# A hybrid decoder step: a weight load issued later, and gathered dot products moved behind the adds of the output projection

**Profiler page.** How to read it: one execution, slowest core, us unless ns; L and a number is a source line. 1 busy time by engine, 2 the same in 40 slices (tenths; PEclk the granted TensorE clock), 3 DMA queues, 4 the chain that set the end, 5 groups by cost and what they waited for, 6 DMA issues and landing times.

```text
span 1942.1 us, 26326 instructions
## 1 busy us (share of the span) xinstructions
PE 1772.6 (91%) x8673; PEld 1355.0 (70%) x8673; DVE 1509.4 (78%) x3499; ACT 628.0 (32%) x1094; POOL 613.1 (32%) x454
## 2 busy tenths in 40 slices
PE   6998899878988898999787899999999999999994
PEld 3655584334576645666676668888888888888883
DVE  4125348667847667999986888999999999999987
ACT  1332121322311201124455334333333343334333
POOL 0000001066630165100000124555555555655630
PEclk9999899966755698999888999999999999999997
DMA  7521324299952497434248889999999999999981
GB/s 283 200 90 44 123 110 169 65 314 321 335 174 73 159 334 273 184 118 172 106 166 318 315 300 358 389 382 384 374 392 404 375 389 389 391 379 394 387 296 46
DMA packets 159767, 508.69 MB, mean 262 GB/s; under 512 B 15248, under 2 KB 76224, under 8 KB 138176
## 3 DMA queue, kind: packets, MB, share of 16 engines
q1 hardware_dynamic: 95168, 272.73, 38.3%
q0 software_dynamic: 64512, 234.91, 31.9%
HBM read 474.69 MB, written 31.45 MB: 261 GB/s over the span
## 4 chain that ended last, share of the span: by engine, by line
PE 55%; DVE 24%; DMA 9%; issue 6%; ACT 3%; POOL 2%; DVEq 0%; SPq 0%; ACTq 0%
PE ps L1109 12%; PE ps L1093 11%; PE ps L1039 6%; PE ps L691 6%; DMA lo<-vr,lo 4%; DVE lo L2183 3%; DMA lo<-ur,lo 3%; PE ps L1080 2%; POOL lo L1613 2%; PE ps L1055 2%; PE ps L804 2%; DVE lo L1756 2%; PE ps L777 1%; PE ps L1001 1%; DVE ul L2152 1%
## 5 line engine op out<-in xcount | busy, mean ns | idle before, releaser
L1613 POOL DMA_INDIRECT lo<-ur,lo x224 | 312.7, 1396 | 733.3 <-DVE lo L2119 320.7
L1613 POOL DMA_INDIRECT lo<-vr,lo x224 | 296.8, 1325 | 523.8 <-DVE lo L2191 318.4
L1109 PE MATMUL ps<-vh,hx 128*128 128x512 f32 x768 | 242.7, 397 | 22.9 <-DVE vl L2156 19.0
L1093 PE MATMUL ps<-xh,uh 128*128 128x320 f32 x832 | 258.0, 310 | 0.0
L1093 PE MATMUL ps<-xl,uh 128*128 128x320 f32 x832 | 257.2, 309 | 0.0
L1093 PE MATMUL ps<-xh,ul 128*128 128x320 f32 x832 | 256.9, 309 | 0.0
L1215 ACT ACTIVATE hi<-ps 128x512 f32<-128x512 f32 (+11 forms) x251 | 146.7, 626 | 310.1 <-PE ps L1039 107.5
L1109 PE MATMUL ps<-vl,hx 128*128 128x512 f32 (+1 forms) x768 | 239.8, 394 | 0.0
L2183 DVE SCALAR_TENSOR_TENSOR lo<-lo 128x1024 f32<-128x1024 f32 x168 | 215.2, 1281 | 16.3 <-DMA lo<-vr,lo 5.4
L1109 PEld LDWEIGHTS ps<-vh,hx 128*128 128x128 f32 x768 | 139.7, 190 | 60.1 <-issue 32.6
L2156 DVE TENSOR_TENSOR vl<-hi,vh 128x1024 fp32r<-128x1024 f32 x128 | 156.2, 1220 | 22.1 <-ACT vh L1215 19.2
(11 more groups left out here) (413 smaller groups left out, 2844.3 us busy)
## 6 DMA issues: line engine op xcount, KB each, us to landing
hi<-ev SPq DMA_DIRECT2D x64, 1024.0 KB, 7.4
hi<-wts SPq DMA_DIRECT2D x22, 2048.0 KB, 7.7
hi<-eu SPq DMA_DIRECT2D x38, 1024.0 KB, 10.9
lo<-eu SPq DMA_DIRECT2D x26, 1024.0 KB, 15.1
gates<-hi SPq DMA_DIRECT2D x10, 2048.0 KB, 7.8
hi<-gates SPq DMA_DIRECT2D x30, 640.0 KB, 12.7
lo<-cache SPq DMA_DIRECT2D x64, 144.0 KB
hi<-cache SPq DMA_DIRECT2D x64, 144.0 KB, 4.2
```

Source lines behind the costliest of these rows:

```text
L1093: last = nc.tensor.matmul(ps[:, 6 + p, 0:GW[1]], a[p][:, k * 128:(k + 1) * 128], b[:, k, :], start=(k == 0 and b is xh and a is uh), stop= ...
L1109: last = nc.tensor.matmul(ps[m, 2 * slot(i) + half, :], a, b[p][:, half * 512:(half + 1) * 512], start=(first and n == 0), stop=(final and ...
L1613: nc.gpsimd.indirect_dma_start(ring[n % RING], None, table, bass.IndirectOffsetOnAxis(idxs[:, i, k:k + 1], 0)).then_inc(r_in[n % RING], 16)
```

**Old kernel.**

- Time, median of 3 runs: 1944.84 us (1943.93 to 1948.74)
- Profiled execution: its own time: 1943.93 us
- Its span in the profile: 1942.1 us
- TensorE (PE) busy: 1772.6 us, 91%
- VectorE (DVE) busy: 1509.4 us, 78%
- ScalarE (ACT) busy: 628.0 us, 32%
- GpSimd (POOL) busy: 613.1 us, 32%
- Mean DMA rate: 262 GB/s

**Reference program.**

```python
def mixer_output(o_lat, h_ml, og, w_kvb, mh_norm_g, w_o, dtype):
    ...
    return jnp.einsum('bte,ed->btd', jnp.concatenate([o_mla.astype(dtype), o_ml], axis=-1), w_o)

def peer_block(x, w_pq, sub_keys, expert_u, expert_v):
    n = x.shape[0]
    q = jnp.einsum('nd,de->ne', x, w_pq).reshape(n, PEER_HEADS, 2, PEER_DQ // 2)
    s = jnp.einsum('nhpc,hpkc->nhpk', q, sub_keys).astype(jnp.float32)
    sv, si = lax.top_k(s, PEER_TOPK)
    cand = (sv[:, :, 0, :, None] + sv[:, :, 1, None, :]).reshape(n, PEER_HEADS, PEER_TOPK * PEER_TOPK)
    cv, ci = lax.top_k(cand, PEER_TOPK)
    e1 = jnp.take_along_axis(si[:, :, 0], ci // PEER_TOPK, axis=-1)
    e2 = jnp.take_along_axis(si[:, :, 1], ci % PEER_TOPK, axis=-1)
    experts = e1 * N_KEYS + e2
    g = jax.nn.softmax(cv, axis=-1)
    act = jax.nn.gelu(jnp.einsum('nhkd,nd->nhk', expert_u[experts], x).astype(jnp.float32))
    return jnp.einsum('nhk,nhkd->nd', (g * act).astype(x.dtype), expert_v[experts])

# in reference(), for the prompt and for the samples:
a_p = mixer_output(o_lat, h_ml, og, w_kvb[l], mh_norm_g[l], w_o[l], dt)
hp = layer_norm(DN_ALPHA * hp + a_p, ln1_g[l], ln1_b[l])
hp = layer_norm(DN_ALPHA * hp + peer(hp, w_pq[l], sub_keys[l], expert_u[l], expert_v[l]), ln2_g[l], ln2_b[l])
```

**Change tried.** The load of weight chunk 16 goes from before the stores of the final states to behind them, together with chunks 17 to 21. It now waits for the last attention values, for the last gated mLSTM tile and for the state stores to have landed. In `output` the dot products of each step come after the step's add instead of ahead of its wait, the first add has none ahead of it, and their numbers change: 18 in place of 22 in this stage, 28 in place of 24 in the keys stage, 46 in both.

```diff
@@ -54,8 +54,8 @@
 U_SAMPLE = 8
 U_OLD = 6
 U_TILE = 4
-U_OUT = (9, 6, 6, 1, 0, 0)
-U_KEYS = (20, 3, 1, 0)
+U_OUT = (5, 5, 5, 2, 1)
+U_KEYS = (16, 5, 5, 2)
 U_PRE = U_QUERY + SB * U_SAMPLE + U_OLD + 3 * U_TILE + sum(U_OUT) + sum(U_KEYS)
@@ -539,18 +539,15 @@
             sp.wait_ge(s["out_state"], 32)
             sp.dma_start(hid[:, ST:TI, :], held.rearrange("i p d -> p i d")).then_inc(s["held_io"], 16)
             sp.dma_start(lnv, ln1).then_inc(s["ln1_in"], 16)
-            sp.wait_ge(s["mla_s"], NJ)
-            sp.wait_ge(s["mla_tps"], NJ - 2)
-            sp.wait_ge(s["ml_h"], TI)
-            chunk(16)
             sp.wait_ge(s["cst_done"], TI)
             sp.dma_start(o_c, cst[:, 0:512]).then_inc(s["out_state"], 16)
             sp.dma_start(o_n, cst[:, 512:516]).then_inc(s["out_state"], 16)
             sp.dma_start(o_m.rearrange("(i p) h -> p i h", p=128), mmab[:, :, 1, :]).then_inc(s["out_state"], 16)
             sp.wait_ge(s["mla_o"], NJ)
-            for n in range(17, 22):
+            sp.wait_ge(s["ml_gated"], TI)
+            sp.wait_ge(s["out_state"], 80)
+            for n in range(16, 22):
                 chunk(n)
-            sp.wait_ge(s["out_state"], 80)
 
             table = gates.rearrange("(c e) (b t) -> e c b t", c=NCH, t=CH)
 
@@ -2007,9 +2004,9 @@
                 for m in range(2 * nt):
                     half, i = m // nt, GROUPS[g][m % nt]
                     r = R[i]
-                    if each:
-                        dots(at, at + each[m])
-                        at += each[m]
+                    if m and each:
+                        dots(at, at + each[m - 1])
+                        at += each[m - 1]
                     dve.wait_ge(s["wo_ps"], WB[g] + m + 1)
                     seg = hid[0:r, i, half * 512:(half + 1) * 512]
                     v.scalar_tensor_tensor(seg, seg, ALPHA, ps[0:r, m % 4, :], ALU.mult, ALU.add).then_inc(s["res_done"], 1)
```

**Effect.** New time over old: 1.0074, so slower.

| | before | changed |
|---|---|---|
| Time, median of 5 runs each | 1944.84 us (1940.18 to 1950.66) | 1960.85 us (1955.60 to 1962.72) |
| Ratio, 95% interval | | 1.0074 (1.0055 to 1.0093) |
| Span of the profiled execution | 1942.1 us | 1959.0 us |
| PE / DVE busy | 1772.6 / 1509.4 us | 1776.2 / 1509.6 us |

The account below looks back on a forecast made before the run. TensorE was taken to still set the keys stage's end, narrowly. Plus 2 us of waiting, minus 5 us of lateness, with 0.5 us given back, turned 1944.8 into about 1942.4 us, range 1938.5 to 1948.

Parts of the forecast that it names:

- the largest chance: Whole kernel: a chance of 0.73 for the same time, against 0.14 for faster and 0.13 for slower.
- The chunk lands 2 us too late for TensorE: Start of output projections: weight chunk 16, issued at about 683, lands at 691.3, adding 2 us of TensorE waiting.
- TensorE then runs its six products in 7.0 us each: Second group's output projections: TensorE keeps its 7.0 us each without a pause, the last ending at about 733.3 us.
- VectorE ends 5 us behind TensorE instead of 10.4: Last norm before the expert-query transposes: VectorE ends at about 738.5, removing 5 us of lateness.
- The rival of the prediction: Output projections: VectorE idles until about 698, ring full, gathers come late; 4 to 7 us, about 1950; slower had 0.13.
- The keys stage gives 0.5 us back: Keys stage: four more dots cost 4.6 us of VectorE's slack, TensorE still sets the end narrowly; 0.5 us lost.
- The 16 us of slack: Keys stage: VectorE is busy 74.36 of 90.4 us, so 16 us were taken as free for added dots.
- "Only three" dots among the last norms: End of the output stage: VectorE has only three dots among the last norms, helping it end 5 us behind TensorE.

**Why the prediction was wrong.**

Forecast were 2.4 us less; measured were 14 us more. The size stayed under 2%, which had the largest chance, but the sign was the other and the time lies outside the range of 1938.5 to 1948 us. There are two causes. The main one by the times is that the change leaves VectorE, and with it the gathers, without work while TensorE waits and makes its first product; the other is the late weight chunk. Moving the first nine dots behind the first add, and nothing else, made the kernel 0.97% slower (0.61 to 1.33). Keeping the late load and putting the dots back left it 0.24% slower (0.09 to 0.39); keeping the moved dots and loading the chunk early left it 0.67% slower (0.40 to 0.93). In the traces the two weigh nearly the same: at the transposes that follow the last norm the dots cost 6.0 us and the load 5.4, against 11.9 for both together. Why the times put the load lower is open.

- **The chunk lands 2 us too late for TensorE: too small.** It was taken to go out at 683 us, when the last values product ends, and to land at 691.3. The 8.3 us taken for landing were enough, it took 7.69. But the chunk waits for the state stores to have landed, which is at 685.2, so it lands at 693.04 and TensorE starts at 693.17, 3.8 us late. In the kernel before, the chunk went out at 674.93 ahead of those stores. With the wait for them taken away the chunk was issued at 682.64, took 9.9 us and landed at 692.54, so the wait alone explains little; the rest is shared between the late issue and the stores ahead of it, which no run takes apart.
- **TensorE then runs its six products in 7.0 us each: wrong for the first.** After TensorE had stood idle for 4.75 us, the granted clock was 0.50, that is 1.2 of 2.4 GHz, from 694 to 696 us; before, TensorE had no such gap and 1.00 there. (From 678 to 686 us it was 0.50 in both kernels with TensorE busy, so a low clock does not always stand behind a gap.) The first product took 8.76 us and the six 43.62 instead of 41.95, another 1.7 us. The Trainium skill says in "TensorE: Matmul & The Clock Gate", Part 1, that the array falls to the lower clock after an idle stretch and comes back after sustained work; by that rule, the trace agrees (clock column, third number from the right, changed kernel):

```profile
690.00:692.00 2.00, 0.00 (x0) 0.00 (x0) 0.00 (x0) 0.00 (x0) 0.00 (x0) 1.00 1.07 459
692.00:694.00 2.00, 0.83 (x2) 0.30 (x3) 0.00 (x0) 0.00 (x0) 0.00 (x0) 0.84 1.03 442
694.00:696.00 2.00, 2.00 (x4) 0.58 (x3) 0.00 (x0) 0.00 (x0) 0.00 (x0) 0.50 0.94 401
```

- **VectorE ends 5 us behind TensorE instead of 10.4: the step that failed.** It ended 16.6 us behind, at 753.4 against 736.8. Of the 11.7 us by which the transposes are late, 5.5 are thus TensorE's lateness and 6.2 the greater distance of VectorE. The forecast took the dots ahead of the first add for a load on VectorE that could go; they were work in an otherwise empty stretch. Before the change six dots run from 683 to 690 us, their buffers are refilled from 684.29, and the DMA engines carry 272 GB/s from 698 to 712. In the changed kernel the first refill goes out at 704.16 and the engines move 40 GB/s in that stretch, then 372 with the third chunk among them. The fourth add came at 735.08 in place of 726.81. What paces VectorE here is when the gathers start, and not its own work: with the early load and the same 22 dots, of which only the first nine stood behind the first add, the transposes came 15.8 us late.
- **The rival of the prediction was the right mechanism, at too low a price and chance.** It said that VectorE idles until 698, the ring stays full, and the gathers are fetched beside chunk 18, for 4 to 7 us if the chunk landed at 693. The chunk landed at 693.04, VectorE idled until 702, and the price was 11.7 us at the transposes and 14 in all. The time of this rival, about 1950 us, was left outside the stated range.
- **The keys stage gives 0.5 us back: it cost 2.1.** The 16 us of slack were taken as one sum, but before the change VectorE spent 12.7 of them waiting for gathers, ahead of the first scores. In the changed kernel it waited there 8.1 us with no dots left, while the twelve dots behind the first three blocks of maxima, four before, were on the chain. So TensorE no longer sets the end of this stage: VectorE ends 1.2 us behind it. In five kernels with more dots behind the first block this cost the same 1.1 to 1.2 us. The other 0.9 us are TensorE's own: its first 32 query matmuls took 11.34 us in place of 10.47, at a mean granted clock of 0.78 in place of 0.84.
- **"Only three" dots among the last norms were counted as a gain: they are a loss.** The kernel before has none there. Moved to the keys stage they gave 2.8 us at the transposes, a part of the 6.0 that the dots cost; the time stayed 0.75% above that of the kernel before.

**What to carry to other kernels.**

Work placed ahead of a wait may be what fills it. Before moving such work, look at which queue it feeds: here a dot product frees a buffer, and whether six of them, 7 us of VectorE work, come first decides if the gathers go on at 684 or at 704 us. Count slack stretch by stretch, ahead of the wait that ends last, and not as one sum over a stage. A large load that is ready to go belongs ahead of waits that it doesn't need and of small stores that nobody waits for, and a few us of lateness on TensorE can also cost clock.

**What the runs showed of the hardware that was not expected.**

Issuing one gather takes GpSimd 0.94 us, but the first one after the first add took 5.12 us in the changed kernel and 6.26 with the nine dots moved. VectorE was then in an unbroken run of dots, five from 702.67 to 708.46 us and six from 700.09 to 707.0, and the issue ended shortly after the run did, at 709.28 and 707.84. In the changed kernel the DMA engines moved nothing from 698 to 709.5 us. With the dots ahead of the add and the load late the long issue is there as well (5.13 and 5.16 us), and the kernel before has one too (4.87 us, from 699.11), with transfers of earlier gathers under way for the first half of it. The Trainium skill tells in "SBUF — State Buffer", Who interferes with whom, of a port pair that VectorE and GpSimd share, and that a VectorE instruction with two SBUF inputs contends with a GpSimd instruction that reads SBUF; the dots have two inputs in SBUF, and the long issues lie beside runs of them, which agrees with this. No run here tested it, and it leaves open why the run of dots from 682.8 us before only stretched the issues to 1.68 and 1.99 us.

The second is what small stores may cost: issued behind a 256 KB store and two of 2 and 10 KB that were still in flight, a weight chunk of 2 MB took 9.9 us to land, against 7.7 us once they had landed. These are two traces; no run leaves the stores out.
